# Modulation blocks spread evenly (2, 1, 2, 1, ...) over the input projection's weight stream

## The edit

`MOD_ITEMS_AFTER` says how many mod blocks follow each of the 13 input blocks in the stream. Before, twelve of sixteen followed the first six input blocks; now nine do. VectorE's order is changed to match: nine mod blocks ahead of the RWKV chain instead of twelve, and seven inside it instead of four. The queue's program also increments a counter semaphore after each wait for a slot that TensorE used.

```diff
-MOD_ITEMS_AFTER = (2, 2, 2, 2, 2, 2, 1, 1, 1, 1, 0, 0, 0)
+MOD_ITEMS_AFTER = (2, 1, 2, 1, 2, 1, 2, 1, 2, 1, 1, 0, 0)
@@ the DMA queue's program
                             sp.wait_ge(mix_used, l * N_PE + before + m + 1)
+                            sp.sem_inc(S["sync_steps"], 1)
                     load_item(l, i)
@@ VectorE's program
-                for m in range(12):
+                for m in range(9):
                     mod_item(m)
...
                 tell(last, "shifted")
-                mod_item(12)
+                mod_item(9)
+                mod_item(10)
                 dve.wait_ge(S["shifted"], 1)
...
                 tell(v.tensor_tensor(t2, t1, t1, ALU.mult), "kk_squares")
-                mod_item(13)
+                mod_item(11)
...
                 tell(last, "kk_clamped")
-                mod_item(14)
+                mod_item(12)
+                mod_item(13)
                 dve.wait_ge(S["z_tanh"], 1)
...
                 tell(last, "bonus_in")
+                mod_item(14)
                 mod_item(15)
                 dve.wait_ge(S["exps_ready"], 1)
```

## The program it belongs to

```python
mod = silu(c) @ w_ada + b_ada                       # 1024 x 6144 weights for each layer
for l in range(2):
    shift1, scale1, gate1, shift2, scale2, gate2 = split(mod[l], 6)
    h = rms_norm(x, norm1_g[l]) * (1 + scale1) + shift1
    p = h @ w_in[l]                                 # 1024 x 3200 weights
    y = concat(rwkv7_mixer(p[..., :1408]), retention_mixer(p[..., 1408:2944]), pool_mixer(p[..., 2944:]))
    x = x + gate1 * (y @ w_out[l])
    h = rms_norm(x, norm2_g[l]) * (1 + scale2) + shift2
    x = x + gate2 * moe_ffn(h, ...)                 # 64 experts of 256 hidden columns, top 8, and a shared one
return rms_norm(x, final_g)
```

## Baseline

| what | value |
|---|---|
| median of three executions | 1753.55 us (1751.4 to 1755.18) |
| the profiled execution: its own time, its span | 1749.04 us, 1747.2 us |
| TensorE busy | 1649.4 us (94%) |
| VectorE busy | 575.0 us (33%) |
| ScalarE busy | 377.8 us (22%) |
| read from HBM | 526.07 MB, 302 GB/s over the span |

### Its profile

One profiled execution on the slowest core, in us unless ns is written; L12 is line 12 of the kernel. 1 busy time (PEld: TensorE's weight loads), 2 busy tenths in 40 slices (PEclk: granted clock), 3 DMA queues, 4 the chain that ended last, 5 costly groups with the idle time before them and its releaser, 6 DMA issues.

```text
span 1747.2 us, 29136 instructions
## 1 busy us (share of the span) xinstructions
PE 1649.4 (94%) x11884; PEld 1208.6 (69%) x11884; DVE 575.0 (33%) x1109; ACT 377.8 (22%) x711; POOL 19.5 (1%) x26
## 2 busy tenths in 40 slices
PE   4998999999999999999989989999999999999998
PEld 3786988766666666666558869887666666666665
DVE  6583866111111111111135838652111111111113
ACT  2032012222222222222121310031222222222222
POOL 0002000000000000000000020000000000000000
PEclk7999999999999999999999999999999999999998
DMA  9987001899999999994768880018999999999952
GB/s 386 379 289 256 1 1 59 351 417 416 417 405 392 399 394 397 393 400 197 265 242 323 289 283 2 1 49 328 417 416 417 412 386 398 390 404 395 399 227 97
DMA packets 128484, 528.17 MB, mean 302 GB/s; under 512 B 11350, under 2 KB 51228, under 8 KB 86812
## 3 DMA queue, kind: packets, MB, share of 16 engines
q1 hardware_dynamic: 124240, 525.47, 76.6%
q10 hardware_dynamic: 4172, 1.68, 0.4%
HBM read 526.07 MB, written 1.05 MB: 302 GB/s over the span
## 4 chain that ended last, share of the span: by engine, by line
PE 86%; DMA 5%; ACT 3%; DVE 3%; issue 1%; ACTq 1%; SPq 0%; PEld 0%; DVEq 0%; PEldq 0%
PE bank L1212 85%; ACT scratch L497 3%; DMA ring<-in_w_in 2%; DMA con<-in_consts 2%; PE bank L1215 1%; DVE scratch L939 1%; DMA ring<-in_w_ada 1%; DMA ring<-in_we_up 1%; ACTq L540 0%; ACT hT L520 0%; DVE scratch L960 0%; DVE scratch L957 0%; DVE scratch L958 0%; ACTq L482 0%; DVE rstd L1195 0%
## 5 line engine op out<-in xcount | busy, mean ns | idle before, releaser
L1212 PE MATMUL bank<-scratch 128*64 128x256 f32 (+6 forms) x4104 | 517.0, 376 | 13.5 <-ACT scratch L497 5.9
L1212 PEld LDWEIGHTS bank<-scratch 128*64 128x64 f32 (+2 forms) x4104 | 340.5, 158 | 175.7 <-issue 79.9
L1212 PE MATMUL bank<-ring,scratch 128*64 128x256 f32 (+1 forms) x2800 | 380.3, 427 | 4.4 <-DMA ring<-in_we_up 2.8
L497 ACT COPY scratch<-bank 128x512 f32<-128x512 f32 (+3 forms) x289 | 160.1, 561 | 947.5 <-PE bank L1212 923.8
L1212 PEld LDWEIGHTS bank<-ring,scratch 128*64 128x64 f32 x2800 | 199.6, 138 | 165.2 <-issue 83.0
L1212 PE MATMUL bank<-hT,ring 128*128 128x256 f32 x1184 | 265.7, 384 | 18.9 <-ACT hT L520 11.3
L1212 PEld LDWEIGHTS bank<-hT,ring 128*128 128x128 f32 x1184 | 225.7, 192 | 53.6 <-issue 11.8
L1128 DVE SCALAR_TENSOR_TENSOR y_lower<-bank,scratch,y_upper 128x512 fp32r<-128x512 f32 x128 | 96.1, 751 | 358.7 <-ACT y_upper L677 358.7
L677 ACT ACTIVATE y_upper<-bank,scratch 128x512 fp32r<-128x512 f32 x128 | 87.9, 687 | 268.1 <-PE bank L1212 268.1
L1118 DVE TENSOR_REDUCE scratch<-bank 64x1 f32<-64x2 f32 x64 | 9.7, 151 | 404.5 <-PE bank L1212 404.5
L1212 PE MATMUL bank<-onehots_turned,y_upper 128*128 128x256 f32 x512 | 126.1, 284 | 3.1 <-DVE y_lower L1128 3.1
(11 more groups left out here) (209 smaller groups left out, 936.7 us busy)
## 6 DMA issues: line engine op xcount, KB each, us to landing
ring<-in_we_gate SPq DMA_DIRECT2D x70, 1024.0 KB, 8.3
ring<-in_we_up SPq DMA_DIRECT2D x70, 1024.0 KB, 12.3
ring<-in_we_down SPq DMA_DIRECT2D x70, 1024.0 KB, 9.7
scratch<-in_we_gate SPq DMA_DIRECT2D x64, 1024.0 KB, 8.8
scratch<-in_we_up SPq DMA_DIRECT2D x64, 1024.0 KB, 12.9
scratch<-in_we_down SPq DMA_DIRECT2D x64, 1024.0 KB, 10.3
ring<-in_w_ada SPq DMA_DIRECT2D x48, 1024.0 KB, 9.5
ring<-in_w_in SPq DMA_DIRECT2D x24, 1024.0 KB, 8.9
```

The lines of the kernel that those rows point to most:

```text
L497: nc.scalar.copy(out_, in_).then_inc(S[told], 1)
L1212: return nc.tensor.matmul(out_, lhsT, rhs, start=start, stop=stop, **kw)
```

## Measured

The edit hardly moved the run time (-0.41%).

| what | before | after |
|---|---|---|
| median, 22 executions each | 1753.38 us (1743.65 to 1756.76) | 1744.22 us (1737.56 to 1751.77) |
| ratio after to before, 95% interval | | 0.9959 (0.9946 to 0.9972) |
| the profiled execution: its own time, its span | 1749.04, 1747.2 us | 1737.56, 1735.7 us |
| TensorE busy | 1649.4 us (94%) | 1645.8 us (95%) |
| VectorE busy | 575.0 us | 574.3 us |

The kernel is 0.41% faster, 7 us by the ratio (5 to 9.5 us by its interval).

A forecast was written before the change was run, and what follows sets the result against it. The prediction took TensorE as the tighter engine by little, held up by the weight stream in each input projection. Removing waits of 3.2 and 3.4 us, with about 1 us left for remaining waits, gave 1748.0 us, range 1744.5 to 1752.5.

The forecast's parts named there:

- That the stream holds TensorE up by 3.2 and 3.4 us: First half of each input projection: TensorE waits for w_in blocks 3.2 us in layer 0, 3.4 us in layer 1.
- That 2.5 items for each block take 6.8 us against 7.19 us of TensorE: Input projection stream: at 2.7 us an item, 2, 1, 2, 1 supplies blocks faster than TensorE uses them; waits should go.
- That VectorE's chain has just the room for the moved blocks: VectorE's chain, 2.35 us a mod block: bonus_in slack falls from 4.4 to about 2 us; 4.7 us just fits before keys_ready.
- That the later slot releases stay ahead of use for the "next" blocks: Slots released later to the next blocks of w_ada still come ahead of their use; no size given.
- That all behind the waits moves up with them: Rest of each layer, after the w_in waits: it hangs on TensorE, so all of it should move up.
- The term -3.2 - 3.4 = -6.6 us, "at best": Input projections of both layers: removing the listed w_in waits saves 6.6 us at best.
- The 1 us set aside for waits that stay: Allowance of about 1 us against the gain, for waits that stay or a late keys_ready.
- The way to the other side: VectorE's chain holds TensorE at bonus_in and keys_ready, delaying slot releases, some 4 us a layer: 1755 us; slower by over 0.2%: 0.06.

## Looking back

### Why the prediction was right, and which sizes it missed

The main cause of the gain is the supply of w_in, the weights of the input projection. Before the change each of the first six input blocks came with two mod blocks, 3 MB in all, and the blocks started 8.0 us apart (393 GB/s), while TensorE needs 6.9 us for one when it runs back to back. With 2.5 MB on average the first eight blocks run without a stop: 57.9 us in layer 0 and 56.9 us in layer 1. Measured at the products behind block 9, this brings 4.9 us in layer 0 and 4.7 us in layer 1; a second trace of the changed kernel has 5.3 and 3.1 us.

- **That the stream holds TensorE up by 3.2 and 3.4 us: right.** With the orders of before and only half of the mod blocks 2 to 11 loaded and summed, the waits vanished in both layers and the products behind block 7 came 4.6 us earlier in layer 0, 3.6 us in layer 1. With nine mod blocks among the first six input blocks as now, but placed 2, 2, 2, 1, 1, 1, waits of 1.9 us in layer 0 and 0.3 us in layer 1 came back.
- **That 2.5 items for each block take 6.8 us against 7.19 us of TensorE: right in its result, wrong in the margin.** 7.19 us is a block between two stops; back to back it is 6.9. By the spacing of 8.0 us for three items the stream needs 6.7 us. So the stream is ahead by about 0.2 us and not 0.4, and one execution (the changed kernel with one more VectorE operation) did wait 0.2 us for w_in.
- **That VectorE's chain has just the room for the moved blocks: right.** TensorE needs two results of this chain, `bonus_in` after block 10 and `keys_ready` after block 11. The forecast was about 2 us left at the first and almost none at the second; the trace has 1.6 and 0.9 us. One more operation of 1.23 us in the chain made TensorE wait 0.43 us at `keys_ready` in each layer.
- **That the later slot releases stay ahead of use for the "next" blocks (the next layer's w_ada): nothing was lost worth naming, but they were not ahead before either.** The waits for w_ada were 3.4 and 3.5 us before and are 3.7 and 2.9 us.
- **That all behind the waits moves up with them: only in part.** In the first pair of traces the 4.9 us of layer 0 were 2.3 us at the start of layer 1. Of the loss, 2.3 us are products that ran slower between 150 and 170 us at a lower granted clock (six of them took 2.84 us instead of 1.57), the rest a longer wait for w_ada.
- **The term -3.2 - 3.4 = -6.6 us, "at best": too small.** It took the waits listed as the whole cost of the stops. At an equal clock the stops cost 9.6 us (5.4 in layer 0, 4.2 in layer 1), an estimate of three parts. The first is the 6.6 us. The second is about 1.9 us for the seven stops: a block between two stops is recorded as 7.17 us and its step is 8.0, but back to back its step is 6.9, so each stop costs 1.1 us where the wait says 0.8. Of the 0.27 us between them 0.16 is the end of the last matmul, recorded as 0.38 us, where 32 in 6.9 us are one each 0.216 us; the other 0.10 is that a block behind a stop is recorded as 7.17 us and one without as 7.07, whose reason no run shows. The Trainium skill, "TensorE: Matmul & The Clock Gate", section "Step-by-step: what each phase is for", has a matmul's drain overlap the fill of the next, which an isolated matmul can't hide. By that rule a stop costs more than its idle time, and these rows agree. The third part is a stop that the list puts down to ScalarE: before block 2 of layer 0 TensorE stood 0.88 us, as ScalarE issued its loads of small parameters until 54.3 us ahead of its first copy. With the new stream it is through at 51.7 us, and the stop, some 1.1 us, is gone. With the order 2, 2, 2, 1, 1, 1 block 2 started at 55.24 us too (55.19 before), and there w_in was the last to come; so ScalarE's loads alone may not have been worth this 1.1 us.
- **A term for the clock was missing.** It is why the two traces of the changed kernel have 4.9 and 4.7 us, and 5.3 and 3.1 us, where the stops alone are 5.4 and 4.2. At the start of each projection TensorE runs below full clock. Against the kernel before, the first trace lost about 0.5 us by this in layer 0 (the first 6.7 us were granted 0.63 of the clock instead of 0.70) and won 0.5 in layer 1; the second trace lost 0.1 and 1.1 us.
- **The 1 us set aside for waits that stay: not needed.** In both traces of the changed kernel no wait for w_in or for VectorE was left in the projection.
- **The way to the other side (VectorE's chain takes the slack and holds TensorE, 1755 us): it did not come with this change, but it lies close.** With the new stream and VectorE's old order (twelve blocks ahead) the kernel took 1755.1 us, 1.0018 of before (0.9997 to 1.0039): TensorE waited 4.0 us for the tanh behind block 7 of layer 0. With the old stream and VectorE's new order it took 1776.3 us: VectorE held the slots, and TensorE waited 8.5 us for block 7 of layer 0. The gain belongs to the two halves together.

The forecast was 1748.0 us, from 1744.5 to 1752.5. The median came out at 1744.2 us, 0.3 us below that range. The kernel before was measured again beside it, and by the ratio to it, 0.9959 of the 1753.55 us that the forecast started from, it is 1746.4 us, inside the range and 1.6 us under the forecast. That this is so near is partly luck, as two missed sizes partly cancelled. The projections gave 8.4 to 9.6 us instead of 5.6. Against that, the granted clock of the changed kernel was lower, 0.977 on the mean against 0.979 for the kernel before, which by (1 - clock) x span is 3 us at most. In the first profiled pair both executions were granted about the same (0.98), and the pair shows 11.5 us: 9.6 from the projections, less 2.7 between them, and 4.5 more behind the second, of which 2.4 are the same 32 matmuls near 1710 us in 6.05 and in 3.67 us. So 9.6 and 11.5 us are those of this pair; the change is worth the 5 to 9.5 us of the ratio's interval.

Why the changed kernel is granted less on the mean stays open. It is not density alone: the variant with 2, 2, 2, 1, 1, 1, only 3 us behind in its projections, was granted 0.981 and took 1741.0 us. By time alone it can't be told from the changed kernel, so that an even order among the nine is better is shown by its waits and not by its time.

### What to carry to other kernels

When one queue feeds two engines, work out for each stretch the bytes that pass between two blocks of the critical engine, and compare their time with that engine's step back to back, not with its recorded block; here 3 MB took 8.0 us and the block 6.9. The list of waits understates what a removed stop is worth: here 6.6 us listed for w_in cost about 8.5 us, and 9.6 us with one more stop in the same stretch that the list puts down to another engine. What is won in one stretch is not yet won at the end: of 4.9 us behind the first projection 2.3 us were left when the second began. An order in a ring of slots and the order in which its users work it off are one thing: changed alone, one half gave nothing and the other lost 1.3%.

### What the runs showed of the hardware

- Waits of TensorE of 4.0 to 8.5 us for the tanh or for w_in were followed by a stretch at half clock (0.50 of full speed, 1.2 GHz) while it worked again: after 4.0 us of idle time the twelve lora products took 3.92 us instead of 2.10, and after 8.5 us an input block took 9.35 us instead of 7.17. The stops of 0.8 to 1.4 us in the projections of the kernel before were followed by no slower block.
- The idle time just ahead doesn't settle the clock. Near the end of the kernel the same 32 matmuls took 6.05 us behind a wait of 1.34 us in one trace (granted clock 0.66) and 3.67 us behind 1.53 us in the other (1.00).
- The stream of weights held 393 GB/s (3 MB each 8.0 us) for a whole stage on one core, and the page's slices in the experts show 417. The Trainium skill, "DMA: Bandwidth & Descriptors", section "Specifications", has a limit of about 358 GB/s for each core from HBM, half of a stack's 716. Both rows lie above it, with one core running, and the measurement decides. An input block with two mod blocks would by that figure, an estimate, come each 8.8 us.
- One multiply by a constant over 128x2048 fp32 took VectorE 1.23 us in place, about half of the 2.35 us of the multiply-add of a mod block of the same size.
- ScalarE's issue of one small load (the router's bias) took 2.73, 1.93 and 3.48 us in the three traces whose stream puts two whole mod blocks behind each of the first input blocks (the kernel before, the old stream with VectorE's new order, and 2, 2, 2, 1, 1, 1), 0.57 to 0.72 us in the four of 2, 1, 2, 1, and 0.47 us with half mod blocks. It starts at 42.4 to 43.3 us in all of them, so the transfers beside it differ; how they do it wasn't tried.
